# The key bias of the long-range scores as rows of the second score pass

## The edit

`BIAS` becomes full height, zero in the rows it does not use. `QS_LOW`, which held the query's remainder against both halves of `KS`, now holds it against the key's half only; its other 64 rows hold the selecting ones of the head. The second pass runs over a new tile `KB`: the rounded key in one half and the bias rows in the other (`KB[0]` for even heads, `BIAS` itself for odd heads). So the product of the query's remainder with the key's remainder is no longer added. A ScalarE copy (`key_again`) fills the key half for each head, one more copy puts the bias rows into `KB[0]`. The own-head tiles lose their bias matmul. The halo tile keeps it, over 128 rows. The causal mask moves to the fp32r constants at twice the value, multiplied by `SLOPE[:, 0, :]`, which is half the identity. `KS` has four buffers instead of five. GpSimd clears `BIAS` and copies the ones into `QS_LOW` in the place of one subtraction per half.

```diff
@@ -140,7 +140,7 @@
         PT = [at(f"PT{i}", (72 + 4 * i) * K, [P, NT, P]) for i in range(2)]
 
 
-        KS = [at(f"KS{i}", (80 + 4 * i) * K, [P, SEQ], F32R) for i in range(5)]
+        KS = [at(f"KS{i}", (80 + 4 * i) * K, [P, SEQ], F32R) for i in range(4)]
         HID = at("HID", 64 * K, [P, FF // P, 2, T], F32R)
         PIN = at("PIN", 120 * K, [P, 2, T])
         GT = at("GT", 100 * K, [P, 16, T])
@@ -184,16 +184,18 @@
         PTA = at("PTA", o + 3072, [P, 3, P])
         o += 4608
         CONST = at("CONST", o, [P, N_CONST])
-        IDENT, CAUSAL, TRIS, TRIN, ONES = (CONST[:, P * i:P * i + P] for i in range(5))
-        CAUSALH, FOLD = CONST[:, 5 * P:5 * P + T], CONST[:, 5 * P + T:N_CONST]
+        IDENT, TRIS, TRIN, ONES = (CONST[:, P * i:P * i + P] for i in range(4))
+        FOLD = CONST[:, 4 * P:N_CONST]
         o += 4 * N_CONST
 
-        N_CONSTR = 2 * BAND + TILES * P + HEADS + P
+        N_CONSTR = 2 * BAND + TILES * P + HEADS + P + P + T
         CONSTR, CONSTR_RAW = at("CONSTR", o, [P, N_CONSTR], F32R), at("CONSTR_RAW", o, [P, N_CONSTR])
         DIST = CONSTR[:, 0:2 * BAND].rearrange("p (a c) -> p a c", a=2)
         SLOPE = CONSTR[:, 2 * BAND:2 * BAND + TILES * P].rearrange("p (a c) -> p a c", a=TILES)
         SEL = CONSTR[:, 2 * BAND + TILES * P:2 * BAND + TILES * P + HEADS]
-        SEL_HALO = CONSTR[:, 2 * BAND + TILES * P + HEADS:N_CONSTR]
+        SEL_HALO = CONSTR[:, 2 * BAND + TILES * P + HEADS:2 * BAND + TILES * P + HEADS + P]
+
+        CAUSAL, CAUSALH = CONSTR[:, N_CONSTR - P - T:N_CONSTR - T], CONSTR[:, N_CONSTR - T:N_CONSTR]
         o += 4 * N_CONSTR
         VEC = at("VEC", o, [P, N_VEC])
         o += 4 * N_VEC
@@ -216,6 +218,9 @@
         VA = at("VA", o, [P, 3, P])
         o += 4 * BAND
         BIAS = at("BIAS", o, [P, SEQ], F32R)
+
+
+        KB = [at("KB0", 96 * K, [P, SEQ], F32R), BIAS]
         o += 4 * SEQ
         FG = at("FG", o, [P, KT_D, 2 * HEADS], F32R)
         o += 4 * KT_D * 2 * HEADS
@@ -243,7 +248,7 @@
         ts = [(t,) for t in range(NT)]
         vec_in, const_in, constr_in, mask_in, h_in, p_in = (landing(n) for n in (
             "vec_in", "const_in", "constr_in", "mask_in", "h_in", "p_in"))
-        constr_set = signal("constr_set")
+        constr_set, bias_clear = signal("constr_set"), signal("bias_clear")
         inv_in = landing("inv_in", [("inv",), ("hmask",)])
 
         x_parts = [(0, 1), (0, 0)] + [(k,) for k in range(1, KT_D)]
@@ -278,7 +283,8 @@
         slab_part, slab_sum = signal("slab_part", split_slabs), signal("slab_sum", split_slabs)
         slab_copied = signal("slab_copied", [("swa0",), ("swa1",), ("proj0",), ("proj1",)])
         q_set = signal("q_set", [("fox",), ("swa",)])
-        qs_high, qs_spread, qs_low = signal("qs_high", [(0,), (1,)]), signal("qs_spread", [(0,), (1,)]), signal("qs_low")
+        qs_high, qs_low = signal("qs_high", [(0,), (1,)]), signal("qs_low")
+        kb_bias, kb_set = signal("kb_bias"), signal("kb_set", [(h,) for h in range(HEADS)])
         ks_high, ks_low = (signal(n, [(h,) for h in range(HEADS)]) for n in ("ks_high", "ks_low"))
         gate_scaled, gate_opened = signal("gate_scaled", [(s,) for s in range(4)]), signal("gate_opened", [(0,), (1,)])
         halves = [(0,), (1,)]
@@ -681,20 +687,20 @@
                 if n < HEADS:
                     on.wait_ge(*qs_low.of())
                     on.wait_ge(*ks_low.of(n))
+                    on.wait_ge(*kb_bias.of())
+                    on.wait_ge(*kb_set.of(n))
                 for half in (1, 0):
                     take(4 + half, *expd["fox"].of(n))
                     o, tok = PS[:, 4 + half, :], slice(512 * half, 512 * half + 512)
                     if n < HEADS:
                         pe.matmul(o, QS_HIGH[:, n, :], KS[n % len(KS)][:, tok], start=True, stop=False)
-                        pe.matmul(o, QS_LOW[:, n, :], KS[n % len(KS)][:, tok], start=False, stop=False)
-                        sel = SEL[0:40, n:n + 1].to_broadcast([40, P])
+                        ins = pe.matmul(o, QS_LOW[:, n, :], KB[n % 2][:, tok], start=False, stop=not half)
                     else:
                         halo_scores("fox", o, lambda j: KT[:, j, tok])
-                        sel = SEL_HALO[0:40, :]
+                        ins = pe.matmul(o, SEL_HALO, BIAS[:, tok], start=False, stop=not half)
                     if half:
                         cols, mask = (slice(512 - OWN, 512), CAUSAL) if n < HEADS else (slice(512 - T, 512), CAUSALH)
-                        pe.matmul(PS[:, 5, cols], IDENT, mask, start=False, stop=False)
-                    ins = pe.matmul(o, sel, BIAS[0:40, tok], start=False, stop=True)
+                        ins = pe.matmul(PS[:, 5, cols], SLOPE[:, 0, :], mask, start=False, stop=True)
                 ins.then_inc(*scored["fox"].up(n))
 
             def fox_turn(n, half):
@@ -864,6 +870,7 @@
             act.activation(FW[:, 1, :], FW[:, 0, :], ACT.Exp).then_inc(*log_act.up("exp"))
             on.wait_ge(*log_dve.of("plus"))
             act.activation(FW[:, 3, :], FW[:, 2, :], ACT.Ln).then_inc(*log_act.up("ln"))
+            on.wait_ge(*bias_clear.of())
             on.wait_ge(*c_masked.of())
             copy(BIAS[0:40, :], CSUM[0:40, :]).then_inc(*bias_high.up())
             split_to(CHUNKS["vb"][0] - 1)
@@ -895,6 +902,13 @@
                     on.wait_ge(*scored["fox"].of(n - len(KS)))
                 rows = head_rows(n % 2)
                 copy(KS[n % len(KS)][rows, :], KT[rows, n // 2, :]).then_inc(*ks_high.up(n))
+
+            def key_again(n):
+
+                if n:
+                    on.wait_ge(*scored["fox"].of(TILE_ORDER[n - 1]))
+                rows = head_rows(n % 2)
+                copy(KB[n % 2][rows, :], KT[rows, n // 2, :]).then_inc(*kb_set.up(n))
 
             for i in range(NT):
                 if i:
@@ -922,7 +936,9 @@
             key_high(0)
             window_copy(TILE_ORDER[7])
             split_to(window_between[0] + AHEAD)
+            copy(KB[0][head_rows(1), :], BIAS[head_rows(0), :]).then_inc(*kb_bias.up())
             window_copy(TILE_ORDER[8])
+            key_again(0)
             split_to(window_between[1] + AHEAD)
             o_copies("swa", "halo", 6)
 
@@ -946,6 +962,8 @@
                     exps("fox", n, PF[slot(n)][:, :], PS[:, 4:6, :].rearrange("p a c -> p (a c)"))
                 if i == TILES:
                     o_copies("fox", "own", 7)
+                if i + 1 < HEADS:
+                    key_again(i + 1)
                 slab_end(fox_between[2 * i + 1])
                 split_to(fox_between[2 * i + 1] + AHEAD)
                 if i == 1:
@@ -1397,6 +1415,7 @@
             for kind in ("swa", "fox"):
                 ins = pool.memset(QH[kind][:, :, :], 0.0)
             ins.then_inc(*zeros_set.up())
+            pool.memset(BIAS[:, :].bitcast(F32), 0.0).then_inc(*bias_clear.up())
             on.wait_ge(*half_set.of())
             on.wait_ge(*x_meaned.of())
             root(R8, MS8, NT).then_inc(*x_rooted.up())
@@ -1408,12 +1427,14 @@
             pool.memset(LF40[:, :, :], 0.0).then_inc(*zeros_f.up())
             on.wait_ge(*constr_in.of())
             pool.tensor_copy(CONSTR[:, :], CONSTR_RAW[:, :]).then_inc(*constr_set.up())
+            on.wait_ge(*constr_set.of())
 
 
             for r in range(2):
+                other = head_rows(1 - r)
+                sel = SEL[other, :].rearrange("p (j r) -> p j r", r=2)[:, :, r:r + 1].to_broadcast([64, PAIRS, OWN])
+                pool.tensor_copy(heads_of(QS_LOW, 1 - r, r), sel)
                 on.wait_ge(*qs_high.of(r))
-                less(heads_of(QS_LOW, 1 - r, r), heads_of(QP["fox"], r, r), heads_of(QS_HIGH, r, r)).then_inc(*qs_spread.up(r))
-                on.wait_ge(*qs_spread.of(r))
                 ins = less(heads_of(QS_LOW, r, r), heads_of(QP["fox"], r, r), heads_of(QS_HIGH, r, r))
             ins.then_inc(*qs_low.up())
 
@@ -1504,17 +1525,18 @@
     q = np.arange(T)
     const = np.zeros((P, N_CONST), np.float32)
     const[:, 0:P] = np.eye(P)
-    const[:, P:2 * P] = np.where(i[None, :] <= i[:, None], 0.0, FAR)
-    const[:, 2 * P:3 * P] = i[:, None] > i[None, :]
-    const[:, 3 * P:4 * P] = -1.0 * (i[:, None] <= i[None, :])
-    const[:, 4 * P:5 * P] = 1.0
+    const[:, P:2 * P] = i[:, None] > i[None, :]
+    const[:, 2 * P:3 * P] = -1.0 * (i[:, None] <= i[None, :])
+    const[:, 3 * P:4 * P] = 1.0
     halo_q = i % HALO
-    const[:, 5 * P:5 * P + T] = np.where(q[None, :] <= halo_q[:, None], 0.0, FAR)
-    const[np.arange(2 * HEADS), 5 * P + T + np.arange(2 * HEADS) % HEADS] = 1.0
+    const[np.arange(2 * HEADS), 4 * P + np.arange(2 * HEADS) % HEADS] = 1.0
     first = SEQ - OWN * (core + 1)
     keys = np.arange(B0, SEQ)
-    constr = np.zeros((P, 2 * BAND + TILES * P + HEADS + P), np.float32)
+    constr = np.zeros((P, 2 * BAND + TILES * P + HEADS + 2 * P + T), np.float32)
     sel = constr[:, 2 * BAND + TILES * P:]
+
```

(6 more changed lines are left out.)

## The program it belongs to

```python
c = jnp.cumsum(jax.nn.log_sigmoid(f_logit), axis=1)
s = jnp.einsum('bhqd,bhsd->bhqs', qb, kh) * scale
s = s + cq[..., None] - c_k[:, :, None, :]
s = jnp.where(k_pos[None, :] <= q_pos[:, None], s, -jnp.inf)
probs = jax.nn.softmax(s, axis=-1)
out = jnp.einsum('bhqs,bhsd->bhqd', probs, vh)
```

## Baseline

| what | value |
|---|---|
| time, median of 3 | 479.99 us |
| the profiled execution: time, span of its slowest core | 485.05 us, 482.6 us |
| PE busy | 470.0 us, 97% of the span |
| DVE, ACT, POOL busy | 276.8, 231.5, 52.7 us |
| granted clock of PE, whole span | 0.942 to 0.949 on seven cores, 0.937 on core 3 |
| granted clock, 150 to 245 us (attention) | 1.00 |
| granted clock, 245 to 300, 300 to 440, 440 to 482 us | 0.90, 0.96, 0.84 |
| PE busy from 207 to 225 us | 18.00 of 18.00 us |
| ACT, DVE busy from 207 to 225 us | 8.32, 9.15 us |

### One profiled run, no edit

How to read it: one execution, slowest core, us unless ns; L and a number is a source line. 1 busy time by engine, 2 the same in 40 slices (tenths; PEclk the granted TensorE clock), 3 DMA queues, 4 the chain that set the end, 5 groups by cost and what they waited for, 6 DMA issues and landing times.

```text
span 482.6 us, 7535 instructions; the slowest of 8 cores (479.3 to 482.6 us)
## 1 busy us (share of the span) xinstructions
PE 470.0 (97%) x3201; PEld 420.8 (87%) x3201; DVE 276.8 (57%) x394; ACT 231.5 (48%) x345; POOL 52.7 (11%) x50
## 2 busy tenths in 40 slices
PE   6999899999999999999999999999999999999995
PEld 3778788977777688888899999999999999999994
DVE  2740077845211495964321789988866753657672
ACT  4734612454332765644240676766654732551361
POOL 0023310000030111443100000000000000005200
PEclk8988899999999999999998899999999999888889
DMA  7969504840001734343758879979888888677761
GB/s 219 325 197 315 175 0 138 249 139 0 1 0 43 220 111 128 112 137 126 215 170 253 239 236 273 276 259 274 276 266 274 244 262 272 224 211 213 237 213 43
DMA packets 25536, 91.26 MB, mean 189 GB/s; under 512 B 3016, under 2 KB 3032, under 8 KB 25376
## 3 DMA queue, kind: packets, MB, share of 16 engines
q1 hardware_dynamic: 23472, 83.40, 55.5%
q0 software_dynamic: 1888, 7.35, 5.3%
q10 hardware_dynamic: 144, 0.04, 0.1%
HBM read 90.26 MB, written 0.52 MB: 188 GB/s over the span
## 4 chain that ended last, share of the span: by engine, by line
PE 80%; DMA 7%; issue 6%; DVE 3%; ACT 2%; POOL 1%; POOLq 0%; SPq 0%; DVEq 0%
PE PS L463 22%; PE PS L474 16%; PE PS L464 8%; PE PS L440 5%; PE PS L442 5%; PE PS L441 5%; DMA XTOK<-in_xtok 4%; DMA XRAW<-in_xt 3%; PE PS L467 2%; PE PS L705 2%; PE PS L717 2%; PE PS L697 2%; PE PS L639 1%; PE PS L688 1%; DVE WIN L1332 1%
## 5 line engine op out<-in xcount | busy, mean ns | idle before, releaser
L1025 DVE TENSOR_TENSOR LOW<-RAW,HIGH 128x1024 fp32r<-128x1024 f32 (+1 forms) x108 | 132.5, 1247 | 33.4 <-ACT HIGH L772 33.0
L772 ACT ACTIVATE HIGH<-RAW 128x1024 fp32r<-128x1024 f32 (+1 forms) x108 | 110.6, 1039 | 60.1 <-DMA RAW<-in_w 59.4
L463 PE MATMUL PS<-ACT_A,HIGH 128*128 128x288 f32 x392 | 99.3, 342 | 0.0
L464 PE MATMUL PS<-ACT_A,LOW 128*128 128x144 f32 x392 | 90.1, 230 | 0.0
L464 PEld LDWEIGHTS PS<-ACT_A,LOW 128*128 128x128 f32 x392 | 75.4, 192 | 0.0
L463 PEld LDWEIGHTS PS<-ACT_A,HIGH 128*128 128x128 f32 x392 | 74.2, 189 | 1.3 <-issue 0.9
L463 PE MATMUL PS<-HID,HIGH 128*128 128x288 f32 x248 | 60.8, 339 | 0.8 <-DVE LOW L1025 0.7
L464 PE MATMUL PS<-HID,LOW 128*128 128x144 f32 x248 | 56.9, 229 | 0.0
L463 PEld LDWEIGHTS PS<-HID,HIGH 128*128 128x128 f32 x248 | 46.6, 188 | 1.1 <-DVE LOW L1025 1.1
L464 PEld LDWEIGHTS PS<-HID,LOW 128*128 128x128 f32 x248 | 47.4, 191 | 0.0
L1183 DVE TENSOR_REDUCE SM<-PS 128x1 f32<-128x384 f32 (+1 forms) x18 | 16.0, 889 | 43.4 <-PE PS L621 29.7
(11 more groups left out here) (244 smaller groups left out, 752.8 us busy)
## 6 DMA issues: line engine op xcount, KB each, us to landing
RAW<-in_w SPq DMA_DIRECT2D x148, 512.0 KB, 4.9
XTOK<-in_xtok POOLq DMA_DIRECT2D x8, 512.0 KB, 8.5
XRAW<-in_xt SPq DMA_DIRECT2D x7, 512.0 KB, 12.4
RAW<-in_misc SPq DMA_DIRECT2D x4, 264.0 KB, 10.2
CONSTR_RAW<-in_constr POOLq DMA_DIRECT2D x1, 1028.0 KB, 11.5
H<-in_xt POOLq DMA_DIRECT2D x1, 576.0 KB, 8.2
XRAW<-in_xt SPq DMA_DIRECT2D x2, 256.0 KB, 6.1
GAIN_OUT<-in_gain_out POOLq DMA_DIRECT2D x1, 512.0 KB, 6.4
```

Source lines behind the costliest of these rows:

```text
L463: pe.matmul(both, high, mv, start=first, stop=False)
L464: ins = pe.matmul(low_o, low, mv[:, 0:T], start=False, stop=False)
L772: return act.activation(dst, src, ACT.Copy, **more)
L1025: return dve.tensor_tensor(dst, src, hi.bitcast(F32), ALU.subtract)
```

## A guess before measuring

TensorE was taken to bound the attention. Savings of 9.8 us for eight own-head tiles and a few tenths for the halo, less under 1 us for added work, gave 471.0 us, range 467.5 to 475.0.

## Measured

Run time went down by 2.5%.

The changed kernel takes 0.9747 of the time of before (95% interval 0.9701 to 0.9793). On the 480.21 us of before in that comparison this is 468.1 us, 12.1 us less. Two executions of the changed kernel in which one die ran at a much lower clock are left out of it, as are such executions in every later comparison. The profiled execution took 468.59 us, span 466.0 us. The one of before, 485.05 us, was slower than each of the four timed ones (478.95 to 481.33 us), so the two profiles lie further apart than the times.

The account below looks back on a forecast made before the run.

Parts of the forecast that it names:

- TensorE sets the time there, so what leaves its stream comes off the end: Long-range attention: TensorE busy throughout, waits of 0.4 us between 190 and 300 us, so removed work shortens the total.
- 1.08 us a tile for two bias passes and the slow restarts behind them, 8.6 us for eight: Own-head tiles: two bias passes take 0.86 us, the two slow restarts behind them about 0.22 us.
- 0.17 us a tile for the mask in fp32r: Own-head tiles: the causal mask should hold TensorE's stream about 0.15 us in fp32r instead of 0.32 us in fp32.
- The whole tile, 1.2 us: Each own-head tile saves 1.2 us of TensorE, 9.8 us for eight; 8 us if the slow restarts stay.
- A few tenths for the halo tile: Halo tile keeps its two bias passes, now over all rows; gain there a few tenths of a us at most.
- Nothing else takes TensorE's place as the limit; under 1 us for all that is added, with ScalarE's copies as the place where it could pinch: Nine ScalarE copies of about 1.05 us fit its holes, smaller ones could pinch; with a GpSimd memset, under 1 us.
- A slightly lower clock behind might take back a microsecond: Stages behind the attention shift earlier as a block; a slightly lower granted clock there could cost a microsecond.
- The way to the other side, ScalarE delaying TensorE by 1.2 us in every iteration: Added copies delay exp and weight splits, TensorE waits, later clock falls: near 482 us; chance of slower 0.04.

## Looking back

### Why the prediction was right, and where it was off

**Main cause.** The gain of the change is TensorE time in the attention stage, 82.3 to 73.7 us, 8.6 us. Nearly all of it is the 16 bias matmuls over 40 rows: with them alone left out of the kernel before, the stage took 74.0 us, 8.3 us less, and with them put back into the changed kernel it took 80.5 us. The two kernels were first measured 12.1 us apart (interval 9.9 to 14.4 us), and nothing shows that what exceeds the 8.6 us comes from the change. The stretch behind the attention took 213.6 us in the profile of before, where the granted clock fell to 0.81 in parts, and 208.4 us near 1.00 in the profile after; on one chip, at equal clocks, it took 213.6 and 214.3 us, and the two kernels lay 9.5 us apart (0.9804 of 483.5 us, interval 7.3 to 11.7 us, which holds the 8.6).

**The time, 471.0 us, 467.5 to 475.0.** Measured 468.1 us, inside the range. The 9.0 us of gain that it was built on compare best with the 9.5 us on one chip and the 8.6 us of the stage. That they agree is in part luck, as terms that were off cancelled.

**TensorE sets the time there, so what leaves its stream comes off the end.** Right. PE was busy 82.61 of 83.00 us in the stage on the chip that ran both kernels, and the stage shrank by 8.5 us there.

**1.08 us a tile for two bias passes and the slow restarts behind them, 8.6 us for eight.** Right for the passes, wrong for the restarts, and so close in total by luck. Leaving the passes out shortened the stage by 8.3 us. The passes hold the stream 0.42 to 0.43 us each, as counted by starts. But the full-row pass behind the first of them, said to hold it 0.33 us because of it, still held it 0.31 us without it. What the bias passes cost beside their own steps lies mostly ahead of them: with them left out the mask held the stream 0.14 instead of 0.32 us and the full-row pass ahead of the second one 0.24 instead of 0.33, and the turn behind the tile (the matmul that transposes the probabilities) held it 0.06 less. That makes 1.2 us a tile, 9.4 us for eight. Some 1.2 us of it were lost again in the four iterations in which a slab of weights ends, where the gate chunk started 0.62 to 0.67 us behind the turn and not 0.35.

**0.17 us a tile for the mask in fp32r.** Right only beside the bias passes. With these put back into the changed kernel the fp32r mask held the stream 0.15 us, as forecast, against 0.32 in fp32. Without them the steps are 0.06 and 0.14 us, and with the mask back in fp32 the changed kernel's stage took 74.1 instead of 73.7 us, 0.4 us for nine tiles. So the savings do not add: the bias passes alone were worth 8.3 us; mask and halo tile alone, with the bias passes kept, were worth 82.3 - 80.5 = 1.8 us; all together gave 8.6 us and not 10.1.

**The whole tile, 1.2 us.** Right: 2.28 us became 1.04, so 1.24 us. The terms add up to 1.25 us, which is 10 us for eight tiles and not the 9.8 us given; nothing hangs on that. In the three short iterations of the loop, start of one head's scores to start of the next, the gain was 1.3 us each (7.31 to 5.99, 7.20 to 5.88, 7.20 to 5.89 us; core 5 before, core 1 after).

**A few tenths for the halo tile.** Right: 0.5 us, 8.2 to 7.7 us from its first score to the first own-head score.

**Nothing else takes TensorE's place as the limit; under 1 us for all that is added, with ScalarE's copies as the place where it could pinch.** This is the step that failed: a chain on the other engines, uncovered by what left, had no term in the sum. Eight tiles at 1.3 us are 10.5 us; the own-head part of the stage gave 8.1. The four long iterations, in which a slab of weights ends and a new one starts, gained only 0.3, 0.8, 0.9 and 0.9 us (9.36 to 9.09, 9.37 to 8.62, 9.36 to 8.46, 9.47 to 8.56). Two things take the 2.4 us back.

The first, some 1.7 us, is the chain that the bias passes had covered. The last gate matmul of a slab ends at 201.40 us, ScalarE copies the sums, VectorE adds them until 202.88, and only then may TensorE refill the banks, at 203.02:

```profile
201.43 0.65 ACT L778 ACTIVATE TMP<-PS 128x576 f32<-128x576 f32 x1 [0.58 <-PE PS L473]
202.12 0.76 DVE L1071 TENSOR_TENSOR TMP<-PS,TMP 128x576 f32<-128x576 f32 x1 [0.72 <-ACT TMP L778]
```

In the four long iterations the gate chunk so started 0.75 to 0.80 us behind the turn, against 0.35 us in the others. ScalarE's new copies are not the cause: with the six for heads 2 to 7 left out the distance was 0.75 to 0.76 us and the stage took 73.8 us, and in the kernel before with only the bias passes left out, which has no such copy, the distance had grown from 0.41 to between 0.62 and 0.67 us. With the bias passes put back into the changed kernel it was 0.41 to 0.42 us.

The second, some 0.7 us, is in the first own-head iteration, where the turn waits for the halo tile's scaled probabilities. Two new ScalarE copies ahead of a weight split push the split back, VectorE's half of it and its maximum come later, so ScalarE's exp begins 5.4 us after the first halo score (163.96 to 169.37) instead of 4.9 us (165.63 to 170.48 in the kernel before). VectorE's scaling is then stretched beside GpSimd, as told below.

```profile
163.29 1.06 ACT L778 ACTIVATE KB<-BIAS 64x1024 fp32r<-64x1024 f32 x1
164.76 1.04 ACT L778 ACTIVATE KB<-KT 64x1024 fp32r<-64x1024 f32 x1
169.37 1.12 ACT L886 ACTIVATE PF<-PS,SM 128x1024 f32<-128x1024 f32 x1
```

So what was added cost under 1 us, as forecast. This share is read from the timeline: no run left these two copies out.

**A slightly lower clock behind might take back a microsecond.** The clock behind the attention moves by more than that, but with the chip and the execution and not with this change. With both kernels on one chip it was 0.97 and 0.83 in the same two stretches for both. On another chip the kernel before, with all its bias matmuls, was granted 0.982 or more on every core in eleven of thirteen executions, so these matmuls do not lower it. What stays open is why the clock is near 1.00 on some chips or executions; the executions of before in the first comparison showed theirs only in one profile.

**The way to the other side, ScalarE delaying TensorE by 1.2 us in every iteration.** Did not happen: ScalarE was busy 9.3 us more in all, and the profile lists 1.1 us of new waits of TensorE in the stage, all on VectorE; by the distances of starts they are the 2.4 us above, 1.1 us in the first iteration, 0.4 to 0.5 in three others and none in the rest.

### What to carry to other kernels

Folding a narrow matmul into the unused rows of one that runs anyway can pay more than its own step, here 1.2 us instead of 0.85 us a tile, since the instructions ahead of the narrow one were held longer too. Price a removed instruction by the distance of starts across its neighbours, and find out by leaving it out which of their slow steps it causes; then look for the chains on other engines that it had covered, here the slab sum, as they take back a share. Judge a gain only with both kernels on one chip: a stage that was not touched differed by 5 us between profiles at different clocks.

### What the runs showed of the hardware

A 40-row matmul between full-row ones loses its overlap. Lines from the timeline of weight loads in one own-head tile of the kernel before:

```profile
207.11 0.19 PEld L689 LDWEIGHTS PS<-KS,QS_LOW 128*128 128x128 f32 x1
207.88 0.18 PEld L697 LDWEIGHTS PS<-BIAS,CONSTR 40*128 40x128 f32 x1
208.30 0.19 PEld L688 LDWEIGHTS PS<-KS,QS_HIGH 128*128 128x128 f32 x1 [0.24 <-issue]
208.96 0.18 PEld L697 LDWEIGHTS PS<-BIAS,CONSTR 40*128 40x128 f32 x1 [0.36 <-issue]
```

The load for `QS_LOW` starts at 207.11, 0.23 us ahead of its matmul at 207.34. The 40-row loads start with their own matmuls, at 207.88 and 208.96, so nothing of them is hidden. The full-row load at 208.30 does so too, but with the bias passes left out the load in its place still starts only 0.03 us ahead of its matmul, and the pass holds the stream 0.31 us instead of 0.33. Charged to the 40-row pass are then its own step of 0.43 us, where a full-row pass of as many columns takes 0.22, and some 0.1 to 0.2 us in the instruction ahead. The Trainium skill, "TensorEngine Tiling (Array Packing)", section Key Properties, says that a change of the tiling mode drains TensorE. If a pass over 40 rows counts as such a change, the longer steps of this trace agree with it; that it does is inferred.

GpSimd and VectorE stretch some of each other's instructions. In the changed kernel the scaling of the halo tile, 0.75 us elsewhere, takes 2.48 us beside a GpSimd subtraction. The VectorE and the GpSimd line:

```profile
170.81 2.48 DVE L1218 TENSOR_SCALAR PF<-PF,SM 128x1024 f32<-128x1024 f32 x1
```

```profile
169.33 3.40 POOL L1398 TENSOR_TENSOR KS<-KT,KS 64x1024 fp32r<-64x1024 f32 x1 [6.57 <-ACT KS L778]
```

The subtraction itself took 3.40 us, where it takes 2.4 us alone: it had started at 169.33, 0.08 us behind a weight split of VectorE, which kept its 1.22 us. In the kernel before the same GpSimd work started at 169.75 us and took 2.37; a weight split of VectorE started at 170.36 and took 2.84 instead of 1.22 us, and TensorE did not wait for it. So the change did not add the collision; it moved it onto an instruction that TensorE needs. The Trainium skill, "Advanced Engine Details and Errata", section VectorE Performance Modes, says that VectorE's second port is shared with GpSimd, and that GpSimd and VectorE instructions that use both ports block each other. The trace agrees: each time the instruction that started later was the longer one. No run moved one of them away, so the cause is read from the overlap.

The granted clock shows 0.81 in whole stretches, which is neither of the levels 1.2 and 2.4 GHz (all eight cores of the kernel before from 410 to 440 us, for one). The Trainium skill, "TensorE: Matmul & The Clock Gate", Part 1, names a limit of 13/16 that takes a whole die; 13/16 is 0.81, and in the kernel before all eight cores stood near the same mean, 0.937 to 0.949. On another chip the same kernel ran at 0.982 to 1.000 in eleven of thirteen executions, so the limit does not hold everywhere.

Matmuls slowed nearly as the number says, but the time did not. The untouched stretch behind the attention, core 0 of the kernel before and then of the changed kernel (busy us of PE, PEld, DVE, ACT, POOL with counts, then granted clock, DMA share, GB/s):

```profile
247.00:460.00 213.00, 212.91 (x1641) 212.04 (x1640) 145.57 (x180) 110.66 (x154) 10.16 (x9) 0.93 0.79 251
```

```profile
237.00:445.00 208.00, 201.67 (x1642) 199.88 (x1641) 146.69 (x180) 110.22 (x154) 11.02 (x9) 1.00 0.85 258
```

TensorE was busy 5.6% longer for as many matmuls, 212.91 against 201.67 us, but the stretch grew only by 2.5%, 208.4 to 213.6 us: near the full clock TensorE had stood idle for 6.3 us in it, and at the lower clock for 0.1 us.
